# Weight conversions moved in GpSimd's DMA queue of a diffusion layer: two early, three before the late attention blocks, four slots there left empty

**Profiler page.** One profiled execution on the slowest core, in us unless ns is written; L12 is line 12 of the kernel. 1 busy time (PEld: TensorE's weight loads), 2 busy tenths in 40 slices (PEclk: granted clock), 3 DMA queues, 4 the chain that ended last, 5 costly groups with the idle time before them and its releaser, 6 DMA issues.

```text
span 4031.6 us, 54408 instructions; the slowest of 8 cores (3991.7 to 4031.6 us)
## 1 busy us (share of the span) xinstructions
PE 3791.6 (94%) x19261; PEld 1684.3 (42%) x19261; DVE 1292.0 (32%) x2515; ACT 1468.6 (36%) x2602; POOL 258.9 (6%) x275
## 2 busy tenths in 40 slices
PE   3789999999989899789999999999999999999998
PEld 2334444333333333334444444444444444444443
DVE  4366775111323223651221322123121322222113
ACT  3246776887767777321110221012110211012101
POOL 0000110100000000560000000000000000000000
PEclk8888999999999999899999999999999999999999
DMA  9948898976999998547444564446444565456443
GB/s 175 197 87 151 158 169 133 169 136 101 143 147 158 145 155 142 207 164 237 156 169 154 180 219 167 157 167 225 171 169 147 187 214 179 151 171 226 148 156 124
DMA packets 227694, 666.27 MB, mean 165 GB/s; under 512 B 53176, under 2 KB 149912, under 8 KB 168168
## 3 DMA queue, kind: packets, MB, share of 16 engines
q1 hardware_dynamic: 120184, 463.40, 35.1%
q0 software_dynamic: 107248, 199.40, 31.5%
HBM read 741.49 MB, written 125.89 MB: 215 GB/s over the span
## 4 chain that ended last, share of the span: by engine, by line
PE 79%; DMA 6%; DVE 5%; ACT 5%; issue 3%; POOL 2%; SPq 0%; another core or an unknown queue 0%; DVEq 0%; ACTq 0%; POOLq 0%
PE ps L781 27%; PE ps L798 26%; PE ps L641 6%; PE ps L658 5%; PE ps L691 4%; PE ps L555 3%; PE ps L666 2%; DMA x1s<-big 1%; ACT big L1013 1%; PE ps L541 1%; DVE big L1090 1%; PE ps L473 1%; ACT big L846 1%; PE ps L822 1%; DMA mixs<-big 1%
## 5 line engine op out<-in xcount | busy, mean ns | idle before, releaser
L781 PE MATMUL ps<-big 128*128 128x512 bf16 x5120 | 1107.8, 379 | 7.1 <-DMA big<-wsc 7.1
L798 PE MATMUL ps<-big 128*128 128x512 bf16 x4864 | 1053.2, 379 | 9.5 <-DVE big L1502 9.5
L781 PEld LDWEIGHTS ps<-big 128*128 128x128 bf16 x5120 | 501.4, 98 | 612.7 <-issue 10.0
L798 PEld LDWEIGHTS ps<-big 128*128 128x128 bf16 x4864 | 474.9, 98 | 580.7 <-issue 11.9
L1013 ACT ACTIVATE big<-ps,big 128x1024 bf16<-128x1024 f32 x584 | 630.6, 1112 | 170.7 <-PE ps L641 168.3
L1054 ACT ACTIVATE big<-ps 128x512 f32<-128x512 f32 x320 | 191.1, 597 | 1174.2 <-PE ps L781 1171.1
L1502 DVE TENSOR_TENSOR big<-big 128x512 bf16<-128x512 f32 x320 | 220.8, 692 | 810.3 <-ACT big L1054 810.3
L641 PE MATMUL ps<-big 128*128 128x512 bf16 x1168 | 352.3, 384 | 27.3 <-ACT big L1013 23.8
L555 PE MATMUL ps<-big 128*128 128x512 bf16 x1504 | 358.4, 395 | 0.0
L658 PE MATMUL ps<-big 128*128 128x512 bf16 x1168 | 349.5, 381 | 4.7 <-DVE big L1326 4.5
L691 PE MATMUL ps<-big 128*128 128x512 bf16 x1280 | 312.9, 385 | 10.7 <-DMA big<-mixs 10.7
(11 more groups left out here) (144 smaller groups left out, 2242.2 us busy)
## 6 DMA issues: line engine op xcount, KB each, us to landing
big<-wsc SPq DMA_DIRECT2D x320, 1024.0 KB, 5.0
wsc<-w_ff POOLq DMA_DIRECT2D x32, 2048.0 KB, 44.5
big<-xs SPq DMA_DIRECT2D x48, 1024.0 KB, 12.9
big<-x1s POOLq DMA_DIRECT2D x36, 1024.0 KB, 19.0
big<-w_mod POOLq DMA_DIRECT2D x32, 1024.0 KB, 28.5
x1s<-big SPq DMA_DIRECT2D x20, 1024.0 KB, 8.5
big<-w_mod POOLq DMA_DIRECT2D x8, 2048.0 KB, 31.4
ys<-big POOLq DMA_DIRECT2D x16, 1024.0 KB, 6.5
```

The costliest lines, as they stand in the source:

```text
L781: m = e.matmul(PSB[j], lhsT=half_v[i % 5][:, kc, j * 128:(j + 1) * 128], rhs=uT2[:, 8 * h + kc, :], start=(h == 0 and kc == 0), stop=(h == ...
L798: m = e.matmul(PSB[4 + t], lhsT=hT[:, q * 8 + kc, t * 128:(t + 1) * 128], rhs=half_v[i % 5][:, kc, :], start=(q == 0 and kc == 0), stop=(q ...
```

**Starting point.**

| what | before |
|---|---|
| median of 3 runs | 4026.12 us (4018.9 to 4027.49) |
| profiled execution | 4033.12 us, span of its slowest core (core 1) 4031.6 us |
| spans of cores 0 to 7 | 4024.4, 4031.6, 4021.4, 3991.7, 4022.4, 4001.5, 4015.2, 4007.7 us |
| TensorE's wait for `w_mod` in the attention blocks, cores 0 to 7 | 23.9, 18.6, 24.1, 10.1, 29.1, 6.2, 21.8, 13.6 us |
| PE busy on core 1 | 3791.6 us (94%) |
| DMA share of core 1 from 700 to 1600 us, in 40 slices | 8999999251686999999999999999999999999996 |
| conversions on core 1 | 32, the first issued at 297.2 us, the last at 1583.7 us |
| issue to landing of a conversion, median | 44.5 us |

**Computes.**

```python
u = _layer_norm(x) * (1.0 + scale1) + shift1
proj = u @ w_in                                  # q 1024, k 256, v 256, p 1024
q, k = rope(rms_norm(q)), rope(rms_norm(k))
attn = softmax(q k^T * scale) v                  # latent: cached context keys and latent keys
pool = pool_mixer(p, w_pool, pool_scale)         # windows 2, 4, 8, 16
mix  = concat(attn, pool) @ w_out
x1   = layer_norm(alpha * x + gate1 * mix) * ln1_g + ln1_b
u2   = _layer_norm(x1) * (1.0 + scale2) + shift2
f    = square(relu(u2 @ w_ff1)) @ w_ff2
x2   = layer_norm(alpha * x1 + gate2 * f) * ln2_g + ln2_b
# shift, scale, gate = six slices of silu(c) @ w_mod + b_mod; all weights are float32
```

**Change tried.** The list of slots for the 32 conversions changes; their number, order and contents do not. Two are now issued in the first pass behind the second tile's tables, when the context values are stored and 5 and 9 groups of the stretch that begins at `G_SHIFT` are reached; the one at tile 4 is gone. Three stand behind the modulation halves 13, 14 and 15. In late blocks 1 to 4 (blocks 10 to 13) the second conversion is left out.

```diff
-N_CONV1 = 10
+CONV_EARLY = [G_SHIFT + 5, G_SHIFT + 9]
+CONV_I = list(range(7, N_SEQ, 3))
+N_CONV0 = len(CONV_EARLY) + len(CONV_I)
+N_CONV1 = N_CONV0 + 3
+CONV_SLOTS = [(_z, _y) for _z in range(11) for _y in range(2) if not (_y == 1 and 1 <= _z <= 4)]
...
-                if i >= 4 and i % 3 == 1:
-                    load_conv(e, (i - 4) // 3)
+                if i in CONV_I:
+                    load_conv(e, len(CONV_EARLY) + CONV_I.index(i))
+                if i == 1:
+                    e.wait_ge(d_vo, 64)
+                    for k, g in enumerate(CONV_EARLY):
+                        e.wait_ge(s_pj, g)
+                        load_conv(e, k)
...
             for h in range(13, 16):
                 load_mod(e, h)
+                load_conv(e, N_CONV0 + h - 13)
 
             for z in range(11):
                 for y in range(2):
                     e.wait_ge(s_S, U_BEG[JOB_B0 + z] + (4, 22)[y])
-                    load_conv(e, N_CONV1 + 2 * z + y)
+                    if (z, y) in CONV_SLOTS:
+                        load_conv(e, N_CONV1 + CONV_SLOTS.index((z, y)))
                     if z < 8:
                         load_mod(e, 16 + 2 * z + y)
```

**Forecast.** TensorE was taken as the bound, with the transfers beside it in late blocks. Removing 18.5 us of waits and about 4 us behind them, less about 5 us, nets 17 to 18 us: 4008 us, 8 in 10 between 3998 and 4023.

**After the run.** Run time went up by 0.54%.

Timed side by side, the kernel with the change took 4047.12 us (median) against 4023.89 us: a ratio of 1.0054, 95% interval 1.0034 to 1.0074. The forecast was 4008 us, a gain.

What follows compares the result with a forecast made beforehand.

Steps and rivals of the forecast that it cites:

- the delay of the first late halves: GpSimd's queue: conversions behind halves 14 and 15 delay the first late halves by some 18 us, which landing time can bear.
- about 5 us: Set against the gain: delayed first late halves, a possible short wait in the last blocks with halves, early conversions beside x tiles.
- its gain of 22.5 us: TensorE, late blocks, slowest core: 18.5 us of waits for halves, plus an estimated 4 us for lower clock and small hitches.
- the 27.1 us of landing time: First late block before the change: a modulation half lands 27.1 us after issue; by the third block 66.6 us.
- the 10.6 us wait: Late blocks, slowest core before: TensorE waits 10.6 us for a modulation half, later 7.9 us; the change should remove both.
- The backlog: GpSimd's queue, late blocks: two conversions and two halves per block; halves land later and later, 27.1 to 66.6 us after issue.
- the 17 to 18 us of the forecast: Whole kernel: predicted net gain, from 18.5 us of waits and 4 us behind them, less about 5 us.
- The rival that was named: First late block's halves land too late, early pair starves the front: new waits some 30 us, 4036 us; slower, chance 0.07.

**Why the prediction was wrong.**

**The cause.** The late attention blocks take modulation loads of 1 MB (the halves of `w_mod`) through the same GpSimd queue that carries the weight conversions (2 MB written each), and that queue is served in order. What a transfer holds the queue for is the time from the landing ahead of it (or from its own issue, where that is later) to its own landing. The change put three conversions right in front of the first late block, and that block's own two stayed. On the slowest core the last two of the three and the first of the block's own landed one behind the other at 979, 1025 and 1052 us, the modulation half behind them (half 16) at 1057.5 us, and TensorE had stood still for 20.3 us by then; half 17, behind one conversion more, cost another 11.9 us. On the mean of the cores the waits for modulation halves rose from 18.4 to 33.3 us, all TensorE waits of the stretch 700 to 1600 us from 52.1 to 64.8 us. That the damage depends on how long these conversions hold the queue was shown by exchanging the contents of four of them, column slabs of `w_ff1` (rows 32 KB apart) for slabs of `w_ff2` (rows 8 KB apart, the same bytes), in the very same slots: 18 to 19 us each in place of up to 39, no wait for a half above 2.9 us, and a time 0.9% below the kernel before (ratio 0.9915, 0.9882 to 0.9948), where the change is 0.5% above it.

**The step that failed: the delay of the first late halves.** The prediction set about 5 us against its gain of 22.5 us. In these 5 us it had the conversions behind halves 14 and 15 (the last two halves loaded ahead of the late blocks), which delay the first late halves by some 18 us, and it said that the 27.1 us of landing time could bear that. The new waits took 32.2 us on the slowest core instead, and 23 to 48 us on each core. Measured on core 3, half 16 went from 11.9 to 75.9 us and half 17 from 17.2 to 89.4 us. TensorE asks for half 16 about 56 us after its issue (issued at 981.6, waiting from 1037.4 us), so a delay of 18 us would have passed and one of 64 us could not. How the 18 us were worked out was not said; two things make them too small. First, the count: of what was issued from 935 us on, three conversions and half 15 stand ahead of half 16 and a fourth conversion ahead of half 17, and all of their work counts that is not done by then. Second, the size: the three, all slabs of `w_ff1`, held the queue for 28, 39 and 35 us (mean of the cores), so that one of them alone is more than 18 us. The trace of before already showed it: conversions 13 to 15 held it for 35, 33 and 37 us, and it was behind them that the 10.6 us wait arose which the change was to remove: on core 1 conversion 15 landed at 1160.7 us, the half behind it at 1171.2 us, and TensorE went on at 1171.3 us.

**What was right.** The backlog was read rightly, and leaving one conversion out of each of four blocks does clear it: no core waits for a half after 1140 us, and the engines' share falls to 0.66 from 1122 to 1190 us on the slowest core. With the contents exchanged the same placement does gain, but that is another kernel, and its gain of 0.9% (about 34 us) is twice the 17 to 18 us of the forecast, so it does not bear the sum out. The early pair, the two conversions put into the first pass, has no part in the waits: without it they were the same, mean 33.4 us; the time without it, 4033.9 and 4045.7 us in two executions, does not settle what it costs in the first pass.

**The rival that was named came true in its first half.** It said that the halves of the first late block land too late behind three conversions, and that the early pair starves the first pass, and gave it 4036 us, with a chance of 0.07 for a slower kernel; the halves did land after TensorE asked for them, and the time was 4047 us. Its second half did not show: the first modulation load behind the first pass was issued at 680 us before and 681 us after, on the mean of the cores.

**What the placement costs is not only that one wait.** The prediction counted only the waits for the halves on the path to the end. With the three conversions one block earlier, no core waited for a modulation half, and still the time was that of the kernel before (ratio 0.998, 0.9954 to 1.0007): beside two `w_ff1` slabs back to back the attention's output stores took 31.4 us on the slowest core, where they had taken 2.5 us, and TensorE waited 19.5 us there for the load that follows them. With the contents exchanged in the kernel before, the waits for the halves were gone too and the time did not move (1.0011, 0.9964 to 1.0058): the jobs' residual tiles were late instead, 24.3 and 25.6 us where their neighbours had taken 12.4 and 11.8 us on the same core. With the four empty conversion slots one block earlier than in the change, the second wait vanished and the first stayed on five cores, 12 to 27 us (0.9971, 0.9922 to 1.002).

**How much of the measured 0.5% is these waits.** From the first modulation load to the last conversion, core 1 needed 893.6 us before and 921.0 us after, by the first and last line of GpSimd's timeline (start, duration, what ended its idle time), here of after:

```profile
677.77 0.74 POOL L1601 DMA_DIRECT2D big<-w_mod  x1 [28.01 <-PE ps L559]
...
1598.79 1.11 POOL L1556 DMA_DIRECT2D wsc<-w_ff  x1 [28.53 <-PE ps L645]
```

On the mean of the eight cores this stretch grew from 894 to 905 us, and all of it behind the first late half (610 to 622 us); from the last conversion to the end both kernels take the same (2441 and 2440 us). So 11 of the 23 us between the medians are seen on the mean of the cores. The slowest core decides, and in the profiled execution it was one whose first pass also ran long: core 3 with a granted clock of 0.82 in 320:450, where it had 1.00 before. Its first modulation load was issued at 697 us, and the latest core's before at 690 us. Such first passes come and go without the pair as well: with the old early slots and the exchanged contents two cores issued it at 693 us, and with the pair and the exchanged contents none later than 678 us. So nothing shows that they are the change's doing, but how much of the 23 us they carry stays open.

**What stays open.** Why a slab of `w_ff1` holds the queue longer. It is not the bytes, which are the same. It is not simply the backlog, since slabs of `w_ff2` in the same slots held it for 18 to 19 us. Nor is every slab of `w_ff1` slow: conversion 11 of the change, issued near 877 us, held it for 21 us, conversion 15 for 21 us. Walking the same slab over 128 rows 32 KB apart, rather than over 16 pieces 4 MiB apart, made it no better: 38, 35 and 26.5 us and a kernel 1.2% slower than before (1.0043 to 1.0192), with the loss ahead of the late blocks. The Trainium skill's page "DMA: Bandwidth & Descriptors", section "Latency and other measured facts", reports that HBM copies with a row pitch of 4 MiB per partition ran at 103 GB/s where a pitch of 512 KiB gave 207, and calls channel aliasing an inference. That pitch lies between partitions, while the 4 MiB steps here lie within a partition's walk. If it carried over to them, the walk without 4 MiB steps would have been quicker; these runs, with narrower rows and a conversion on the way, do not show it.

That GpSimd's queue is served in order is read from the landings: in the traces of all eight kernels, on all cores, none of its 9152 transfers landed before one issued ahead of it. The Trainium skill's page "DMA: Bandwidth & Descriptors", section "Queues, rings and completion order", says of the queues of SyncE and ScalarE that each DMA engine consumes a ring's descriptors in order, but that a later transfer may complete before an earlier one. The order of consumption agrees with what GpSimd's queue shows here; a completion out of order does not occur on it in these traces.

**What to carry to other kernels.**

Bulk work without a deadline must not stand ahead of small loads with one in the same in-order queue: for each slot, add up what the transfers ahead still need and compare the sum with the time until the load is asked for (here 56 us of room on the slowest core, and 76 us needed). Take that size from the landings of neighbours in the trace, transfer by transfer, and not from an average: of two transfers with equal bytes, one held the queue for 18 us and the other for 35. And when one wait vanishes and the time does not move, sum all waits of the stretch: it was the sum that went with the time, and not the wait that had been aimed at. It was 33 us in the one kernel that was clearly faster, 46 to 53 us in the three that could not be told from the kernel before (52 us), and 65 and 81 us in the two that were slower.

**What the runs showed of the hardware.**

- Transfers on GpSimd's queue landed in the order of issue without an exception, 9152 of them in the eight traces.
- A conversion of a `w_ff1` slab held GpSimd's queue for 35, 33 and 37 us in the backed-up late blocks before, and the four of `w_ff2` slabs right behind them for 18 to 21 us each. With their slots exchanged in the kernel with the change, the long times went with the contents: 18 to 19 us for `w_ff2`, then 38 and 27 us for the first two of `w_ff1`.
- A `w_ff1` slab is not slow everywhere: conversions 10 to 12 took 22, 22 and 17 us on core 1 before, in the first and second late block. What it has to meet to become slow was not separated.
- While GpSimd's queue is backed up, transfers on SyncE's queue land late too: stores of 128 KB took 31.4 us where the same stretch of the same core before shows 2.5 us, and a residual tile of 1 MB 24.3 us in place of 12.4 us.
- After a wait of 20.3 us TensorE ran at the lower clock: the granted clock of the 58 us around it was 0.82, and the first pair of matmuls of scores behind the wait took 1.03 us, where the last pair before it had taken 0.59 us.
